# Half of the cached values moved from among the gates to among the key tiles

## What was changed

The values of the first four sequences (nine chunks) are loaded and multiplied among the key tiles of the last four, from the fifth key chunk of these on; the nine value chunks of the last four sequences stay among the gates, and the first half's heads are gathered behind gate 1 instead of gate 4. The ring, the chunks and the matmuls are the same.

```diff
@@ -107,12 +107,12 @@
     return a.astype(np.float32), m.astype(np.float32), spread.astype(np.float32)
 
 
-V_BEHIND = (2, 3, 3, 3, 3, 2, 2, 0)
+V_BEHIND = (1, 1, 1, 2, 2, 1, 1, 0)
 
 
 def value_steps():
 
-    out, v = [], 0
+    out, v = [], 1 + 2 * BH
     for gate, n in enumerate(V_BEHIND):
         out.append(("G", gate))
         out += [("V", v + i) for i in range(n)]
@@ -126,7 +126,7 @@
 def chunk_kinds():
 
     steps = ["W" if kind == "G" else "C" for kind, _ in V_STEPS]
-    return ["W"] * N_IN + ["C"] * (N_CACHE // 2) + steps + ["W"] * (KT + N_DENSE)
+    return ["W"] * N_IN + ["C"] * (3 * N_CACHE // 4) + steps + ["W"] * (KT + N_DENSE)
 
 
 class Tally:
@@ -181,6 +181,30 @@
 TILES = cache_tiles()
 NT = len(TILES)
 NQ = NT // BH
+VALUES_BEHIND = (0, 0, 0, 0, 1, 2, 2, 2, 2)
+
+
+def cache_list():
+
+    out, v = [(0, 0, q) for q in range(NQ)], 0
+    for q, n in enumerate(VALUES_BEHIND):
+        out.append((0, 1, q))
+        out += [(1, 0, v + i) for i in range(n)]
+        v += n
+    return out + [(1, 1, q) for q in range(NQ)]
+
+
+CACHE_LIST = cache_list()
+
+
+def values_after(m):
+
+    q, last = divmod(m - NT, BH)
+    if not (0 <= q < NQ and last == BH - 1):
+        return []
+    return [sum(VALUES_BEHIND[:q]) + i for i in range(VALUES_BEHIND[q])]
+
+
 CACHE_SLOTS = 8
 
 
@@ -203,7 +227,7 @@
 
 MAX_AT, EXP_AT, SCALE_AT, PT_AT = 3, 6, 9, 14
 
-EX0_GATE = 4
+EX0_GATE = 1
 
 
 AFTER = {5: [("ut", 0)], 7: [("ut", 1)], 9: [("st", 0)], 27: [("yp", c) for c in range(PG)]}
@@ -364,7 +388,7 @@
 NW_LAYER, NW_ATT = len(C_OF), sum(kind == "W" for kind in KINDS[:N_ATT])
 NW = NW_LAYER + NW_ATT
 CACHE_ORDER = {c: n for n, c in enumerate(c for c, kind in enumerate(KINDS) if kind == "C")}
-CACHE_CHUNK = list(CACHE_ORDER)
+CACHE_CHUNK = {CACHE_LIST[n]: c for c, n in CACHE_ORDER.items()}
 W_MERGE, W_BRANCH, W_OUT, W_UP, W_DOWN = N_IN, N_IN + KT, N_IN + 3 * KT // 2, NW_ATT, NW_ATT + N_UP
 
 def hidden_place(f):
@@ -777,7 +801,7 @@
                 for c in range(N_IN):
                     send(L, c, [(view(slot(c), KT, 256), columns(io["w_in"][L], 256 * c))])
                 def send_cache(c):
-                    kv, half, n = CACHE_ORDER[c] // (HB * NQ), CACHE_ORDER[c] // NQ % HB, CACHE_ORDER[c] % NQ
+                    kv, half, n = CACHE_LIST[CACHE_ORDER[c]]
                     b0 = half * BH
                     if n == 0:
                         src = io["cache_kv_g0"][L, b0:b0 + BH, :, kv].rearrange("b m h d -> m b (h d)")
@@ -787,9 +811,9 @@
                             "b (m r) v h d -> m r b v (h d)", r=DIL[g])[:, t, :, kv]
                     send(L, c, [(view(slot(c), BH, 512), src)])
 
-                for c in range(C_CACHE, C_CACHE + N_CACHE // 2):
+                for c in range(C_CACHE, C_CACHE + 3 * N_CACHE // 4):
                     send_cache(c)
-                c = C_CACHE + N_CACHE // 2
+                c = C_CACHE + 3 * N_CACHE // 4
                 for kind, n in V_STEPS:
                     if kind == "V":
                         send_cache(c)
@@ -1038,7 +1062,7 @@
 
                 def cache_tile(kv, half, n):
                     where, i, g, b, t = TILES[n]
-                    c = CACHE_CHUNK[(HB * kv + half) * NQ + where]
+                    c = CACHE_CHUNK[kv, half, where]
                     if n == 0 or TILES[n - 1][0] != where:
                         wait_chunk(e, L, c)
                     return view(slot(c) + 512 * i, 512)
@@ -1118,10 +1142,6 @@
                         cache_step(m)
                     if v < NU:
                         turn_probs(v)
-                for m in range(REST, HB * NT + LAG):
-                    cache_step(m)
-
-
                 def gather_heads(half):
                     job = ("ex", half)
                     S.wait_free(e, job)
@@ -1154,6 +1174,11 @@
                         if (n, x) == (KT - 1, 0):
                             gather_heads(1)
                     done.append(split_used)
+
+                for m in range(REST, HB * NT + LAG):
+                    cache_step(m)
+                    for v in values_after(m):
+                        cache_values(v)
 
                 for kind, n in V_STEPS:
                     if kind == "V":
```

## The computation

```python
for layer in range(DEPTH):
    u, q, k, v, gates = project(rmsnorm(xs, norm_attn[layer]), w_in[layer], ...)
    for gi, (win, dil) in enumerate(ATT_GROUPS):          # (128,1) (512,4) (2048,16)
        c = caches[gi][layer]                             # (8, win, 2, 8 heads, 64)
        k_all = concatenate([c[:, :, 0], k[:, :, gi]], axis=1)
        v_all = concatenate([c[:, :, 1], v[:, :, gi]], axis=1)
        o, l = band_attention_sample(q[:, :, gi], k_all, v_all, ...)
        # sc = q . k_all[idx] - alibi;  p = softmax(sc);  o = p @ v_all[idx]
    att_o = combine_groups(outs, lses)
    g = sigmoid(gates)
    xs = xs + (g[..., 0, :] * (pool_o @ w_bp) + g[..., 1, :] * (att_o @ w_ba)) @ w_o
    xs = xs + ffn(rmsnorm(xs, norm_ffn[layer]))           # dense, then mixture of 8 experts
```

## The kernel as it stood

| | before |
|---|---|
| median of three runs | 2051.72 us (2047.53 to 2054.33) |
| profiled execution, its own time | 2050.56 us |
| its span in the profile | 2048.8 us |
| TensorE (PE) busy | 1960.2 us, 96% |
| VectorE (DVE) busy | 619.2 us, 30% |
| ScalarE (ACT) busy | 492.4 us, 24% |
| mean HBM rate over the span | 268 GB/s |
| key tiles and gates of the first layer, about | 200 to 370 us |
| those of the second layer, about | 820 to 980 us |

### One profiled run, no edit

One profiled execution on the slowest core, in us unless ns is written; L12 is line 12 of the kernel. 1 busy time (PEld: TensorE's weight loads), 2 busy tenths in 40 slices (PEclk: granted clock), 3 DMA queues, 4 the chain that ended last, 5 costly groups with the idle time before them and its releaser, 6 DMA issues.

```text
span 2048.8 us, 45433 instructions
## 1 busy us (share of the span) xinstructions
PE 1960.2 (96%) x20817; PEld 1341.5 (65%) x20818; DVE 619.2 (30%) x1047; ACT 492.4 (24%) x755; POOL 143.5 (7%) x205
## 2 busy tenths in 40 slices
PE   6998988999998998988989999999999999999997
PEld 5998866989998998866985353534435353534434
DVE  4455632654435355632551110010111101010111
ACT  3434432344433444432331000000000000000000
POOL 0113100112200113200100000000000000000000
PEclk8999999999999999999989999999999999999998
DMA  7543789735544543679536999999999999999994
GB/s 229 165 140 115 224 270 323 223 124 165 165 165 142 166 144 122 205 258 322 183 129 211 389 374 371 391 364 390 367 384 362 385 386 367 384 373 381 362 389 184
DMA packets 211588, 552.68 MB, mean 270 GB/s; under 512 B 11220, under 2 KB 107516, under 8 KB 194866
## 3 DMA queue, kind: packets, MB, share of 16 engines
q1 hardware_dynamic: 207184, 541.67, 73.1%
q0 software_dynamic: 3072, 8.00, 1.1%
q10 hardware_dynamic: 1138, 0.06, 0.0%
HBM read 542.28 MB, written 7.76 MB: 268 GB/s over the span
## 4 chain that ended last, share of the span: by engine, by line
PE 90%; DMA 3%; DVE 3%; ACT 2%; issue 1%; SPq 0%; DVEq 0%; ACTq 0%
PE psum L870 84%; PE psum L878 7%; DMA low_part<-in_w_in 3%; ACT w_split L1416 1%; DVE w_split L1671 1%; DMA high_part<-in_const_a 0%; DVE high_part L1678 0%; DVE low_part L1664 0%; ACT low_part L1450 0%; ACT low_part L1396 0%; DVE low_part L2097 0%; DVE xn_tok L1975 0%; DVE low_part L1763 0%; ACT high_part L1404 0%; DVE high_part L1768 0%
## 5 line engine op out<-in xcount | busy, mean ns | idle before, releaser
L870 PE MATMUL psum<-low_part 128*32 128x512 f32 (+3 forms) x6926 | 683.1, 527 | 9.9 <-ACT low_part L1396 5.6
L870 PE MATMUL psum<-xn_split,w_split 128*128 128x288 f32 x3744 | 529.8, 302 | 35.5 <-DVE w_split L1671 16.2
L870 PEld LDWEIGHTS psum<-xn_split,w_split 128*128 128x128 f32 x3744 | 516.5, 193 | 59.4 <-DVE w_split L1671 30.3
L870 PEld LDWEIGHTS psum<-low_part 128*32 128x32 f32 (+2 forms) x6926 | 237.8, 114 | 387.0 <-issue 376.7
L1671 DVE TENSOR_TENSOR w_split<-low_part,w_split 128x2048 fp32r<-128x2048 f32 x105 | 240.9, 2294 | 389.4 <-ACT w_split L1416 389.4
L870 PE MATMUL psum<-low_part,high_part 128*32 128x256 f32 (+3 forms) x6636 | 348.2, 360 | 4.1 <-DVE low_part L1664 2.7
L870 PEld LDWEIGHTS psum<-low_part,high_part 128*32 128x32 f32 (+1 forms) x6636 | 214.7, 111 | 129.4 <-issue 19.4
L1416 ACT ACTIVATE w_split<-low_part 128x2048 fp32r<-128x2048 f32 x105 | 200.9, 1914 | 381.1 <-PE psum L870 247.4
L878 PE MATMUL psum<-high_part,low_part 128*128 128x128 f32 (+3 forms) x1001 | 137.4, 283 | 14.0 <-DMA high_part<-in_const_a 9.7
L1396 ACT ACTIVATE high_part<-psum 128x384 f32<-128x384 f32 (+2 forms) x72 | 35.8, 498 | 468.6 <-PE psum L878 437.1
L878 PEld LDWEIGHTS psum<-high_part,low_part 128*128 128x128 f32 (+3 forms) x1001 | 110.1, 142 | 55.2 <-issue 40.8
(11 more groups left out here) (136 smaller groups left out, 991.3 us busy)
## 6 DMA issues: line engine op xcount, KB each, us to landing
low_part<-in_we_down SPq DMA_DIRECT2D x112, 1024.0 KB, 7.6
low_part<-in_cache_kv_g SPq DMA_DIRECT2D x72, 1024.0 KB, 5.6
low_part<-in_we_gate SPq DMA_DIRECT2D x64, 1024.0 KB, 8.2
low_part<-in_we_up SPq DMA_DIRECT2D x64, 1024.0 KB, 7.2
low_part<-in_w_in SPq DMA_DIRECT2D x56, 1024.0 KB, 5.1
low_part<-in_we_gate SPq DMA_DIRECT2D x64, 768.0 KB, 6.6
low_part<-in_we_up SPq DMA_DIRECT2D x64, 768.0 KB, 6.7
low_part<-in_w_dense SPq DMA_DIRECT2D x33, 1024.0 KB, 5.3
```

Of the source, the lines that this page charges most:

```text
L870: signal(e.matmul(out, lhsT, rhs, start=start, stop=stop, skip_group_check=mixed), inc)
```

## A guess before measuring

TensorE was to bound the gates: started 16 us later but lasting 65 us plus 0 to 2.5, not 90.5, they save 7 to 10 us a layer, 16 us in all: 2036 us, range 2025 to 2047 us.

## On the chip

Change in run time: +0.71%.

The changed kernel takes 2065.85 us (median of four runs, 2064.1 to 2069.24) beside 2050.43 us for the kernel before (four runs, 2047.53 to 2054.33): a ratio of 1.0071, with a 95% interval of 1.0056 to 1.0086. It is slower by some 15 us. The profiled execution took 2069.24 us, with a span of 2067.4 us (before 2048.8 us). The same instructions ran (45433 in both profiles), and each layer loses a part: the first branch projection of the first layer starts at 381.2 us, 13.6 us later than before, and that of the second at 1009.7 us instead of 992.2 us, 17.5 us later, so 3.9 us more.

A forecast was written before the change was run, and what follows sets the result against it.

The forecast's parts named there:

- the start of the first gate: First layer: weights landed at 289 us and split, the first gate starts at 293 us, 16 us later than before.
- the transfers ahead of it: From 240 us up to the first gate's weights: some 16 chunks at 3.1 us each, 49 us, landing at 289 us.
- The term on the other side: Gates: TensorE bounds them, 62 us of matmuls and about 3 us of small work against 53 us of transfers.
- The strongest way to slower: Key/value stretch at some 280 GB/s, low clock two or three gates: about 4 us a layer, 2060 us; slower 0.07.

## Review

### Why the prediction was wrong

The prediction was 2036 us, a gain of about 16 us; measured were 2065.85 us beside 2050.43 us, a loss of 15 us.

**The main cause.** ScalarE has one order of work, and in it the split of the first gate's weights stands ahead of the last key copies. Before the change those weights came right behind the last key chunk and had landed almost when ScalarE got there: it waited 1.00 us (3.29 us in the second layer). The change puts the moved value chunks ahead of them in the ring of five 1 MB slots, so that they can be sent only when the slot of the sixth of the nine value chunks comes free, at 287.2 us of the first layer. ScalarE then waits 23.62 us in the first layer (24.10 us in the second) with key copies behind it, and TensorE, which needs them to have a PSUM bank free, stands 12.35 us (12.17 us). With the split alone moved behind the last key copy, the time fell from 2065.85 us to 2053.94 us, a ratio to before of 1.0014 in place of 1.0071: four fifths of the loss. The same late split in the kernel before gave nothing (2058.71 us beside 2051.37 us), so the gain comes from the wait that the change had made. With only a quarter of each moved value chunk loaded, moving the split behind the copies saved 13.8 us (2056.36 to 2042.53 us). With the weights sent ahead of six of the value chunks and the split left where it was, ScalarE's wait was gone too and the time fell to 2055.61 us; but the first gate still started at 304.8 us, as TensorE waited for moved values instead, 6.04 us at one chunk. ScalarE did nothing else in those 23.62 us, though the next copies waited; this agrees with the Trainium skill, "PSUM — Partial Sum Buffer", section "Engine vs sequencer instructions", by which the queues of ScalarE and VectorE are strict FIFO.

**The step that failed: the start of the first gate.** The prediction added to the landing of the first gate's weights only their split, 1.92 and 2.30 us, and set the start at 293 us. It took the split to be work at the end of a line. On ScalarE it stood in the middle of one. Measured was 308.1 us.

**The term that was mis-sized: the transfers ahead of it.** Without the stall the start was still 299.8 us, 6.8 us later than forecast. The prediction took the queue to run on at 338 GB/s from 240 us, and so the weights to land at 289 us (its 16 chunks of 3.1 us are 49.6 us, not 49). In the run without the stall they landed at 295.5 us: the rate fell to 239 and 274 GB/s between 250 and 270 us, since a chunk goes only when the one five ahead of it has been used, and TensorE was busy with other work at the time (the new keys' scores of 3.85 us, the first values with the new keys' values of 3.83 us). The trace of the kernel before shows a like dip in these windows, with no value moved:

```profile
250.00:260.00 10.00, 8.61 (x143) 7.35 (x142) 5.08 (x9) 4.48 (x11) 0.00 (x0) 1.00 0.85 254
260.00:270.00 10.00, 9.63 (x161) 8.21 (x150) 5.68 (x8) 5.27 (x7) 0.00 (x0) 1.00 0.90 291
```

(Window, length, busy time of PE, PEld, DVE, ACT and POOL, granted clock, DMA share, GB/s.) How much of it is bytes was measured by loading only a quarter of each moved value chunk: the start came 4.1 us sooner, at 295.7 us. So with 7 MB fewer a layer it was still later than the 293 us forecast with all of them; the weights were sent only at 285.0 us. The rest of the delay hangs on when a slot comes free, and so on TensorE's own work ahead of it (busy for 40.6 of the 48.9 us from the new keys' scores to the first gate), more than on the bandwidth.

**The term on the other side was right in kind and 3 to 8 us too good.** TensorE was to bound the gates, with 65 to 67.5 us in place of 90.5 us. The stretch took 73.1 us in the changed kernel and 70.4 us without the stall. In the changed kernel most gates ran back to back at 6.65 us, with two waits of 2.01 and 1.46 us left, and one gate at 8.06 us. The balance without the stall is thus 22.7 us later at the start and 20.1 us less in the gates: 2.6 us lost in the first layer, where 7 to 10 us gained had been forecast. Most of both sums is work that only changed places. The stretch from the new keys' scores to the first gate, and the gates themselves, in the kernel before and then with the late split in the changed kernel:

```profile
245.35:277.11 31.76, 27.56 (x440) 23.75 (x438) 15.13 (x23) 12.52 (x23) 0.00 (x0) 1.00 0.86 277
277.11:367.59 90.48, 81.39 (x566) 63.83 (x563) 25.16 (x20) 24.95 (x31) 0.00 (x0) 0.94 0.90 301
245.70:299.77 54.07, 41.01 (x518) 27.55 (x517) 14.96 (x24) 12.83 (x23) 0.00 (x0) 0.95 0.94 322
299.77:370.21 70.44, 68.47 (x484) 58.47 (x485) 24.93 (x20) 25.61 (x31) 0.00 (x0) 0.97 0.84 278
```

TensorE's busy time falls by 12.9 us in the gates and rises by 13.5 us ahead of them. Its idle time falls by 7.1 us in the gates (from 9.1 to 2.0 us) and rises by 8.9 us ahead of them (from 4.2 to 13.1 us). The waiting moved with the values, and the moved values alone, in that order of sending, are worth nothing.

**The strongest way to slower** was named as slow transfers of some 280 GB/s and a low clock for two or three gates, 4 us a layer. A part of both is there. The 50 us from 240 us moved 304 GB/s, one gate of the eight ran slowly (8.06 us), and the clock granted in the ten microseconds of the stall was 0.50, the level of 1.2 GHz: behind the 12.35 us of idling eight key turns took 1.94 us, and 1.09 us at full clock. But they are not the main cause. With the wait on ScalarE taken away most of the loss was gone, though the transfers still ran at 239 and 274 GB/s from 250 to 270 us.

**What stays open.** The loss without the stall, 0.14% (0.01 to 0.28%), is near what can be measured. One other order of sending was tried, the weights ahead of six value chunks, and only with the early split; whether an order exists in which the moved values pay stays open. The first half's heads gathered at gate 4 as before gave 2072.32 us, a ratio of 1.0105 (1.0075 to 1.0135); that excludes the earlier gathering as a cause of the loss. Whether it helps is not shown, as this interval overlaps that of the changed kernel (1.0056 to 1.0086).

### What to carry to other kernels

When transfers change their order in a shared queue, look in every engine's order of work for the places that wait for one of them, and ask what due work stands behind each: the wait that was 1.0 us became 23.6 us without a line of ScalarE's being touched. In a ring, count in slots as well as in bytes: a chunk can't be sent before the one a ring's length ahead has been used and its slot has been given back, so moving chunks ahead of it ties its sending to the consumer's progress. Price a moved transfer by that turn, and then by the rate that the queue reaches while its consumer is busy elsewhere.

### What the runs showed that was not expected

Leaving out three quarters of nine chunks' bytes in each layer shortened TensorE's stall from 12.35 to 8.15 us only, and the whole program from 2065.85 to 2056.36 us. And moving the split of the first gate's weights behind the last key copy, which mended most of the changed kernel's loss, made the kernel before slower, 2058.71 us beside 2051.37 us. In its trace the transfer queue waits 2.7 us for that later split, a wait that the kernel before doesn't have; that the slot held longer makes the whole difference is not shown.

A slot that has been used is not yet a slot that is free: in the changed kernel the value chunk multiplied at 287.2 us gave its slot back only with the next matmul, which stood in the stall, and the transfer waiting for the slot was issued at 300.0 us.
